# Five branch gate panels ahead of the first turning, and u copied out of its bank ahead of the gelu

## What was changed

Five gate panels are used ahead of the pool's product, where one was. Panels 0 to 2 are projected right after the small attention gates, ahead of the first turning; panel 3 after the compressed scores, ahead of `turn(0)`; panel 4 where panel 0 was, ahead of `weigh(1)`. The pool's panel moves from place 9 of the ring's stream to place 13, and `gates_till` becomes 5, 6, 8, 10, 12, 14, 16 where it was 1, 3, 6, 8, 11, 13, 16. Bank 7 has to be free earlier, so DVE copies u into the pads ahead of its part of the gelu, with a wait of its own for `cmp_hidden`. The function `branch_gates` is moved up in the program, unchanged.

```diff
 R_UQ = 0
-GATES_EARLY = 1
+GATES_EARLY = 5
+GATES_AT = (0, 3, 4, GATES_EARLY)
 R_POOLW = R_UQ + KT + GATES_EARLY
...
             ins.then_inc(gates_summed, 1)
+            branch_gates(*GATES_AT[0:2])
             pe.wait_ge(cmp_act, 1)
             turn_rows(1, scr[:, 0, 0:256]).then_inc(cmp_turned, 1)
...
             ins.then_inc(cmp_scored, 1)
+            branch_gates(*GATES_AT[1:3])
             turn(0)
...
-            branch_gates(0, GATES_EARLY)
+            branch_gates(*GATES_AT[2:4])
             weigh(1)
...
+            dve.wait_ge(cmp_hidden, 1)
+            u = psum[:, U_BANK, 0:4 * (HALO + OWN)].rearrange("p (g t) -> p g t", g=4)
+            dve.tensor_scalar(pads[:, :, 0:HALO], u[:, :, 0:HALO], core[:, CO_HALO:CO_HALO + 1], None, ALU.mult)
+            dve.tensor_copy(pads[:, :, HALO:], u[:, :, HALO:]).then_inc(pads_made, 1)
+
             hb, sq = bank(0, 256), scr[:, 1, 0:256]
             dve.wait_ge(cmp_sq, 1)
...
             dve.tensor_scalar(G[:, :, :], G[:, :, :], 0.5, 0.5, ALU.mult, ALU.add).then_inc(gates_made, 1)
-
-            u = psum[:, U_BANK, 0:4 * (HALO + OWN)].rearrange("p (g t) -> p g t", g=4)
-            dve.tensor_scalar(pads[:, :, 0:HALO], u[:, :, 0:HALO], core[:, CO_HALO:CO_HALO + 1], None, ALU.mult)
-            dve.tensor_copy(pads[:, :, HALO:], u[:, :, HALO:]).then_inc(pads_made, 1)
```

More of the change, by code:

```diff
@@ L870, in turn_rows, with branch_gates @@
                 return ins
+            def branch_gates(first, end):
+                for i in range(first, end):
+                    q, k = divmod(i, KT)
+                    if k == 0:
+                        pe.wait_ge((pads_made, pooled_made)[q], 1)
+                    project(R_GATES[i], h_own[:, k, HALO:], GATE_BANK[q], k == 0, k == KT - 1).then_inc(ring_used, 1)
             pe.wait_ge(w1_landed, 32)
@@ L929, in weigh @@
                 ins.then_inc(weighed, 1)
[L931 to L937, removed]
             pe.wait_ge(cmp_hidden_T, 1)
```

## What the kernel has to compute

```
h = x * (1 + mod) + mod ; x = layer_norm(ALPHA * x + gate * swiglu(h))          # first feed-forward, width 2816
h = x * (1 + mod) + mod ; z = h @ w_mix_in                                      # u_pool, q, keys, values, g_nsa, g_br
y_a = pool_mixer(u_pool) @ w_branch_a                                           # window means of 2, 4, 8, 16 tokens
y_b = nsa_attention(q, keys, values, g_nsa) @ w_branch_b                        # compressed, selected, window branch
g_a, g_b = split(sigmoid(g_br)) ; y = (g_a * y_a + g_b * y_b) @ w_mix_out
x = layer_norm(ALPHA * x + gate * y) ; the same with a second swiglu ; layer_norm
compress(k): gelu(blocks @ w1) @ w2                                             # the gelu chain of this case
```

## The kernel as it stood

| | us |
|---|---|
| runs shown, median of 3 | 614.61 (611.6 to 655.22) |
| the profiled execution, time | 609.84 |
| its span, slowest core (core 6) | 608.0 |
| spans of its eight cores | 603.7 to 608.0 |

### Profiler output for the unedited kernel

The page is one execution under the profiler, slowest core; times in us unless marked ns, Lnnn a source line. Parts: engine busy times, 40 slices in busy tenths (PEclk is TensorE's granted clock), DMA queues, the critical chain, the costliest instruction groups (busy, mean ns, idle before and its releaser), DMA issues.

```text
span 608.0 us, 7876 instructions; the slowest of 8 cores (603.7 to 608.0 us)
## 1 busy us (share of the span) xinstructions
PE 585.1 (96%) x3150; PEld 436.6 (72%) x3150; DVE 291.6 (48%) x487; ACT 178.4 (29%) x266; POOL 203.7 (34%) x101
## 2 busy tenths in 40 slices
PE   7999999999999999999999999999998999999974
PEld 3677888888888888888888888898895644533311
DVE  2644688864664664655468561169143421321002
ACT  3444743232232233233222212247112322210010
POOL 0333455543543543543455355446322000000000
PEclk8999999999999999999999999999998599999988
DMA  8992767776566566565666975339999589999993
GB/s 257 338 312 78 218 208 231 243 210 185 169 207 182 166 208 186 163 197 162 172 198 199 291 240 178 92 87 316 321 316 325 201 264 321 337 336 316 341 326 127
DMA packets 49908, 140.21 MB, mean 231 GB/s; under 512 B 5328, under 2 KB 10320, under 8 KB 48464
## 3 DMA queue, kind: packets, MB, share of 16 engines
q1 hardware_dynamic: 49728, 139.63, 72.5%
q10 hardware_dynamic: 144, 0.08, 0.1%
HBM read 139.42 MB, written 0.26 MB: 230 GB/s over the span
## 4 chain that ended last, share of the span: by engine, by line
PE 89%; DMA 7%; DVE 2%; ACT 1%; POOL 1%; issue 0%; DVEq 0%; SPq 0%; ACTq 0%
PE psum L628 21%; PE psum L630 21%; PE psum L629 21%; PE psum L727 10%; DMA ring<-in_ffn_out 3%; DMA ring<-in_ffn_in 2%; PE psum L643 2%; PE psum L927 2%; PE psum L755 1%; PE psum L869 1%; PE psum L879 1%; PE psum L656 1%; PE psum L907 1%; DMA colv<-in_cols 1%; PE psum L675 1%; PE psum L758 1%
## 5 line engine op out<-in xcount | busy, mean ns | idle before, releaser
L594 POOL TENSOR_TENSOR w_lo<-raw,w_hi 128x1024 fp32r<-128x1024 f32 x74 | 185.7, 2511 | 237.9 <-ACT w_hi L1085 237.9
L628 PE MATMUL psum<-h_hi,w_hi 128*128 128x512 f32 x352 | 138.6, 394 | 0.4 <-DVE h_lo L1631 0.4
L629 PE MATMUL psum<-h_lo,w_hi 128*128 128x512 f32 x352 | 137.1, 390 | 0.0
L630 PE MATMUL psum<-h_hi,w_lo 128*128 128x512 f32 x352 | 137.1, 389 | 0.0
L1521 DVE SCALAR_TENSOR_TENSOR acc<-ada_raw,cact,acc 128x512 f32<-128x512 f32 x98 | 120.9, 1271 | 31.8 <-DMA ada_raw<-in_ada_w 31.6
L1085 ACT ACTIVATE w_hi<-raw 128x1024 fp32r<-128x1024 f32 x74 | 77.9, 1052 | 64.7 <-PE psum L630 33.3
L628 PEld LDWEIGHTS psum<-h_hi,w_hi 128*128 128x128 f32 x352 | 66.1, 188 | 16.7 <-issue 2.5
L630 PEld LDWEIGHTS psum<-h_hi,w_lo 128*128 128x128 f32 x352 | 66.1, 188 | 14.1
L629 PEld LDWEIGHTS psum<-h_lo,w_hi 128*128 128x128 f32 x352 | 66.1, 188 | 13.4
L628 PE MATMUL psum<-act_hi,w_hi 128*128 128x512 f32 (+1 forms) x198 | 72.9, 368 | 0.0
L630 PE MATMUL psum<-act_hi,w_lo 128*128 128x512 f32 (+1 forms) x198 | 72.4, 366 | 0.0
(11 more groups left out here) (289 smaller groups left out, 722.8 us busy)
## 6 DMA issues: line engine op xcount, KB each, us to landing
ada_raw<-in_ada_w SPq DMA_DIRECT2D x112, 256.0 KB, 5.2
raw<-in_ffn_in SPq DMA_DIRECT2D x44, 512.0 KB, 4.4
ring<-in_ffn_in SPq DMA_DIRECT2D x32, 512.0 KB, 8.7
ring<-in_mix_w SPq DMA_DIRECT2D x24, 512.0 KB, 10.8
ring<-in_ffn_out SPq DMA_DIRECT2D x22, 512.0 KB, 17.3
ada_first<-in_ada SPq DMA_DIRECT2D x8, 1024.0 KB, 14.0
raw<-in_ffn_out SPq DMA_DIRECT2D x16, 448.0 KB, 4.1
ring<-in_ffn_in SPq DMA_DIRECT2D x16, 384.0 KB, 15.8
```

What stands on the lines that cost most here:

```text
L594: gp.tensor_tensor(w_lo[:, p % 4, :], raw[:, p % 2, :], w_hi[:, p % 4, :].bitcast(F32), ALU.subtract).then_inc(split_done, 1)
L628: pe.matmul(o_, w_hi[:, wslot, ws], xh, start=first, stop=False)
L629: pe.matmul(o_, w_hi[:, wslot, ws], xl, start=False, stop=False)
L630: return pe.matmul(o_, w_lo[:, wslot, ws], xh, start=False, stop=last)
```

## Timing with the edit

The edit saved 1.3% of the run time.

The median falls from 613.11 us to 605.00 us (four runs of each kernel); the ratio is 0.9866 with an interval of 0.9825 to 0.9907, 8.2 us. One run of either kernel, 655 and 628 us, in which the cores of one die had a lower clock throughout, is left out of the ratio; the medians of the three others are 611.60 and 604.47 us. The forecast was 607.0 us, 1.2% under the 614.61 us that was shown as the median of before; the measurement is 1.3% under its own median of before, inside the 2% that were given as "no change". The profiled execution took 605.54 us where that of before took 609.84.

A forecast was written before the change was run, and what follows sets the result against it. The DMA stream, with a hole where SP waits, was taken as the bound. The slowest core's 6.5 us gain less 0.5 for thin places made 6 us: profile 603.8, plus 3.2, median 607.0 us, range 601.0 to 613.0.

The forecast's parts named there:

- The bound and the hole: Ring transfers set the end; SP's 7.2 us wait ahead of panel 41 leaves core 6 missing 9.3 us of transfer.
- The copies of u at nothing: DVE's copies of u, moved ahead of its gelu part, cost nothing, with 0.3 us of cover left.
- Panels 0 to 2 at 0.9 us: Three gate panels ahead of the first turning outlast PE's 1.78 us gap and start the turning 0.9 us later.
- The clock: PE's clock, with the gap filled: kept or only briefly lost on most cores, long lost on at most one.
- the rival with 0.20: Clock still drops for long on one core, bringing 4 us of the hole back: 608 to 612 us, chance 0.20.
- SP's wait "gone or under 2 us": Sign of being right: SP's wait for the pool's product at L986 is gone or under 2 us.
- The thin places: Charge of 0.5 us for places in the loop where the panel stream only just holds, as at 302 GB/s.
- The rival of a full queue that delivers 302: With all eight cores streaming, 36.2 MB at 302 GB/s end 1.4 us later than now: 616 us, chance 0.03.
- A fixed tail of 10.8 us: From the last landed panel of the second feed-forward to the chain's end: 10.8 us, ending core 6 at 598.2.
- core 3 the slowest at 601.5: Core 3 saves at most 4.0 us, from 605.5 to 601.5, and becomes the slowest; the span falls by 6.5 us.
- PE stays behind this line: PE's panels of the second feed-forward end at 586.0, 2.6 us earlier, against 587.4 for transfers, so DMA ends last.
- The profile to the median: Forecast median set 3.2 us above the expected profiled time of 603.8, giving 607.0.

The follow-up runs named there:

- (1): Changed kernel with one more SP wait, so panel 41 is issued only after the pool's product, as before the change: 0.9952 of the kernel before.
- (2): Kernel before with three dummy panels ahead of the first turning and one ahead of `turn(0)`, no slot freed earlier: 0.9918 of the kernel before.
- (3): Changed kernel with no panel ahead of the first turning, panels 0 to 3 all ahead of `turn(0)`: 0.9898 of the kernel before.
- (4): after_again: the changed kernel itself, run again on another chip beside the three experiments before it: 607.1 us, 0.9874 of the kernel before.
- experiment 9: two_ahead: changed kernel with two panels instead of three ahead of the first turning, and two ahead of `turn(0)`: 0.9900 of the kernel before.
- tail_light: Changed kernel with eight small matmuls of unused result, one behind each of outward panels 12 to 19: 0.9904 of the kernel before.
- less_bytes: Changed kernel with 1.03 MB less to transfer, layer-norm rows sent as two partitions and spread by matmuls: 602.44 us (0.9843), again 602.92 us (0.9817).
- less_bytes_tail: less_bytes with eight small matmuls of unused result, one behind each of outward panels 12 to 19: 0.9879 of the kernel before.

## Afterwards

### Why the prediction came out as it did

- *The bound and the hole*: right. On every core the chain that ended last still comes out of a ring transfer, the hole is closed, and the latest of the last awaited panels lands at 591.3 instead of 597.2. On core 6 it came at 568.10 + 20.54 = 588.6 us where 587.4 was worked out, and core 6's span is 599.5 where 598.2 was.
- *The split.* The working took the closed hole as the gain and the clock as what doubles the hole. Experiments 1 to 3 bear this out: with the clock kept and the hole left, 0.5% (1) or 0.8% (2); with the early slots and a clock that falls, 1.0% (3); 1.3% together (4). The terms overlap, as a kept clock shortens the same hole, and the intervals, 0.3 to 0.5% to either side, allow no finer split.
- *The copies of u at nothing*: right, with 0.4 us of cover where 0.3 was read. *Panels 0 to 2 at 0.9 us*: 0.83, and whether this is on the path is below what experiment 9 can show.
- *The clock*, "kept or only briefly lost on most cores, long lost on at most one": it was not lost on any from 465 to 500. The bound was drawn one core too cautiously, and the rival with 0.20 did not come.
- *SP's wait "gone or under 2 us"*: missed. It is 4.9 us on every core. The sign was badly chosen: the lead of five queued panels is what counts, and DMA share 0.99 to 1.01 shows that it lasts.
- *The thin places*, 0.5 us: in 500 to 510 the cores moved 311 to 333 GB/s. The rival of a full queue that delivers 302 is out; from 520 to 570 it was 330 to 332 on all eight with no hole on any. The Trainium skill, HBM Reference, section Specifications, has about 358 with both cores of a pair streaming; the measured rate decides here.
- *A fixed tail of 10.8 us, and core 3 the slowest at 601.5*: this is the step that failed. Core 3 ended at 597.1; it saved 8.4 us where "4.0 us at most" was given. It reached the gelu's table load 1.4 us earlier in this execution, and the rest beyond the 4.0 is not accounted for. The slowest was core 7 at 603.7, then core 2 at 603.3. The step took one tail for all cores, and each core's gain from its missing bytes of 475 to 500. Instead, the last awaited panels land between 586.3 and 591.3, latest on core 7, and the tails of these two cores are 12.4 and 16.0 us: 1.6 and 1.7 us of that are matmuls at the lowered clock, which the prediction looked for only around the hole, and the other 3.5 us of core 2 are panels that PE still had to work off. So the sum was good to 1.3 us on core 6 and 4.4 us too cautious on core 3, and yet the profiled span fell by 4.3 instead of 6, by cores that it did not look at.
- *"PE stays behind this line", 586.0 against 587.4*: the sum does not come out. 532.9 + 54 x 0.87 + 16 x 0.65 are 590.3 (589.4 without the first panel, which had ended at 532.9), and with 2.6 us less 587.7 or 586.8, so no margin followed from these terms. The statement held for another reason: PE was ahead by far more than 2.6 us. On core 6 it began the first panel of the second feed-forward at 522.4 where it had been 531.8, and it then waits 8.6 us for outward panels.
- *The profile to the median*: the profiled time was worked out as 603.8 and came at 605.54; the median was set 3.2 us above it and came 0.5 us below. The two errors, 1.7 us one way and 3.7 the other, partly cancel in the forecast, and that part is luck. At an interval of 0.9825 to 0.9907 (5.7 to 10.7 us) the forecast's 1.2% lies inside.

What stays open: why single cores reach the compression late, a different one in each execution. It lies ahead of the change and was not tried. Nor does lateness alone name the slowest core: it did in the profiles of the change (cores 7 and 2), of tail_light and of two_ahead (core 5, table load at 468.53, 604.3 us), but in after_again core 2 was as late as core 4, and in less_bytes the slowest, core 2, had its table load at 463.78 like its neighbours. Also open is what the clock lost in the tail is worth to the kernel: 1.6 to 1.7 us on the slowest core in both profiles of the change, but no run gave it back without other work on PE (0.3 to 0.4% more for tail_light than for the change, 0.4% for less_bytes_tail against less_bytes, all with overlapping intervals).

### What to carry to other kernels

In a kernel where one in-order queue feeds a ring of slots, look for the use that frees the next stage's first slot: work that can be done early in a neighbour's idle time frees it, and the wait behind it may stay as long as the queue is full. The same filling keeps PE's clock, which a kernel of dummy work can price on its own. When the cores differ by more than the lead that remains, work the end out for the core that arrives last, not for the one that the profile of before shows, and look at the clock behind its last waits.

### What the hardware showed that was not expected

- Idle time of 1.78 us among small matmuls and transposes stood ahead of a fall from the 2.4 GHz level on seven of eight cores, before and in experiment 3, on core 6 of before until about 484; the eighth core had the same 1.78 us and kept its clock. Filled with wide matmuls it cost the clock on none (the change, experiments 1, 2 and 4). Four dummy panels, 3.5 us of work, made the kernel of before 0.8% faster.
- In the tail, PE waiting for one panel after another lost the clock on some cores (0.82 and 0.84 on core 2, 0.74 on core 7 from 590 to 595), with single waits of 2.1 us at most; the last panels took 1.6 and 1.7 us longer for it.
- Eight cores streaming at once without a break hold 330 to 332 GB/s each over 50 us. A core that streams on when others have finished gets more: core 6 of the kernel before had 420 GB/s from 594 to 596, when four of the others were at 14 GB/s or none. The Trainium skill, HBM Reference, section Specifications, says the same of a core that streams alone. So a core that comes late may get part of its delay back, at the end and not where it lost it; no run tried this.
